# A hybrid decoder layer on eight cores: earlier halo rows, a sample output on four column tiles, last residuals from row buffers

## What was changed

- SP no longer waits for the first weight group before it issues the halo and sample rows; the loads of tile 1 wait for the first and second weight group (`X1GATE` 1, 1, 2, 2) instead of the second, second, second and fourth.
- `WORDER` has group 8 seventh, ahead of 2 and 7. The planner's numbers are new, and `START` and `BESIDE` list some projections and outputs in another order. `sgs`, the SiLU of the samples' gates, is planned later.
- The samples' output is one step: its 1024 columns are four parts of 256, each on its own 32-column tile of the array, at partitions 0, 32, 64 and 96 of one bank. DVE adds the residual part by part; the residual is loaded and the result stored in four DMAs each.
- The residuals of tile 3 are read from `xb0` to `xb3`, where its rows still lie; four loads of `xr` go. The last block is stored in two halves, each as soon as it is added.
- The copy `snu`, which writes into a buffer that the pooling history is read from, waits for the second step `hist` of PE.

```diff
--- before.py
+++ after.py
-TOOK = {"group": 1.43, "nrm": 0.25, "pp": 0.39, "xt": 0.06, "sc": 0.31, "pv": 0.5, "small": 0.17}
-LAG = {"z": 0.25, "nrm": 0.75, "ln": 0.02, "nq": 1.55, "pp": 3.8, "pp_out": 0.02, "out": 0.02, "xh": 1.43, "xt": 3.99,
-       "xe": 0.11, "sc": 0.02, "mk": 1.36, "ea": 0.08, "el": 0.71, "eb": 2.52, "mix": 3.33}
-BLOCKS = {0: (0.38, 4.3, 2.28, 4.51), 1: (0.04, 8.32, 3.06, 6.96), 2: (1.29, 6.62, 3.49, 6.66),
-          3: (-0.11, 5.43, 2.67, 5.01)}
-ROWS = {0: (0.88, 2.63), HALO: (12.65, 0.75), 1: (26.1, 4.22), SMP: (1.74, 1.73), 2: (4.69, 2.13), 3: (5.85, 9.03)}
-WORDER = [0, 3, 4, 5, 6, 1, 2, 7, 8]
-LANDED = [10.0, 13.9, 26.8, 33.0, 36.5, 41.5, 42.2, 42.9, 42.9]
-X1GATE = [2, 2, 2, 4]
-MISC = {"att0": 42.49, "pool0": 50.2, "snk": 14.87, "kt": 6.14, "hist": 19.77, "snu": 23.18, "spl": 26.35,
-        "spp": 31.53, "ssc": 24.66, "sgs": 1.44}
+TOOK = {"group": 1.43, "nrm": 0.25, "pp": 0.39, "xt": 0.06, "sc": 0.31, "pv": 0.5, "small": 0.16}
+LAG = {"z": 0.25, "nrm": 0.77, "ln": 0.02, "nq": 1.55, "pp": 3.8, "pp_out": 0.05, "out": 0.02, "xh": 1.54, "xt": 3.99,
+       "xe": 0.11, "sc": 0.02, "mk": 1.36, "ea": 0.08, "el": 0.79, "eb": 2.52, "mix": 3.33}
+BLOCKS = {0: (0.38, 4.3, 2.28, 4.58), 1: (0.04, 8.32, 3.06, 7.1), 2: (1.2, 6.62, 3.57, 6.66),
+          3: (0.1, 4.5, 2.67, 5.01)}
+ROWS = {0: (0.6, 1.5), HALO: (12.84, 0.46), 1: (26.58, 4.22), SMP: (1.75, 1.34), 2: (4.69, 1.97), 3: (5.74, 9.03)}
+WORDER = [0, 3, 4, 5, 6, 1, 8, 2, 7]
+LANDED = [9.9, 13.7, 27.9, 35.6, 36.5, 41.5, 42.8, 43.2, 43.3]
+X1GATE = [1, 1, 2, 2]
+MISC = {"att0": 42.49, "pool0": 50.2, "snk": 15.29, "kt": 6.14, "hist": 16.91, "snu": 23.18, "spl": 26.35,
+        "spp": 31.53, "ssc": 24.09, "sgs": 4.17}
...
+START = [(0, V), (0, Q0 + 1), (0, K), (HALO, K), (0, Q0), (HALO, V), (0, Q0 + 2), (0, Q0 + 3), (0, GA0), (0, GA0 + 2),
          (0, GA0 + 3), (0, GA0 + 1), (0, U0), (0, U0 + 1), (1, V), (1, K), (HALO, U0), (1, Q0), (0, U0 + 2),
-         (0, U0 + 3), (1, Q0 + 1), (0, GP0 + 2), (0, GP0 + 1), (0, GP0), (0, GP0 + 3), (1, Q0 + 2), (1, U0 + 2),
-         (1, Q0 + 3), (1, U0 + 3), (1, U0), (1, U0 + 1), (SMP, K)]
-
-BESIDE = {1: [V, K, None, Q0, None, Q0 + 1, None, U0, None, Q0 + 2, None, U0 + 3, U0 + 2, U0 + 1, None, None, Q0 + 3,
+         (0, U0 + 3), (1, Q0 + 1), (0, GP0), (0, GP0 + 2), (0, GP0 + 1), (0, GP0 + 3), (1, Q0 + 2), (1, U0 + 2),
+         (1, Q0 + 3), (1, U0 + 3), (1, U0 + 1), (1, U0), (SMP, K)]
...
@@ -221,9 +221,17 @@
-    if nh == 1:
+    if nh == 1 or (src, b) == (LAST, 3):
...
+def sample_output(line):
+    line.take_bank("out", SMP, 0, 1)
+    line.pe(1.2, "out", SMP, 0, 1)
+    line.on("DVE", line.now + LAG["out"], "out", SMP, 0, 1)
+    line.read_out(line.now + LAG["out"] + 1.2, "out", SMP, 0, 1)
+    line.on("SP", line.now + 1.5, "out", SMP, 0, 1)
...
-        if t == 2 and GA0 <= j < GA0 + 2:
-            output(line, SMP, 0, j - GA0)
+        if t == 2 and j == GA0 + 1:
+            sample_output(line)
...
@@ -726,19 +746,28 @@
-                    mx, rows = (mixTs, N) if src == SMP else (mixT[src % 2], 128)
                     bank = bank_of(("out", src, b, nh))
+                    if src == SMP:
+
+                        pe.wait_ge(s_mixs, 1)
+                        pe.wait_ge(s_dve, max(C.by_dve[("pp", src, g)] for g in range(4)))
+                        bank_free(pe, ("out", src, b, nh))
+                        for m in range(8):
+                            pe.wait_ge(s_wout[m], 16)
+                            for i in range(4):
+                                ins = h.matmul(bank[32 * i:32 * i + N, 0:256], mixTs[:, m, 0:N],
+                                               wout[:, m, i * 256:(i + 1) * 256], start=(m == 0), stop=(m == 7),
+                                               tile_position=(0, 32 * i))
+                        ins.then_inc(s_fill, 1)
+                        continue
...
-                        ins = h.matmul(bank[0:rows, :], mx[:, m, b * 128:b * 128 + rows],
+                        ins = h.matmul(bank[:], mixT[src % 2][:, m, b * 128:(b + 1) * 128],
                                        wout[:, m, nh * 512:(nh + 1) * 512], start=(m == 0), stop=(m == 7))
...
@@ -1027,13 +1056,23 @@
-                    dve.wait_ge(s_xr[m % 2], 16 * (m // 2 + 1))
+                    res, come, count = xr[m % 2], s_xr[m % 2], xr_count(m)
+                    if src == LAST:
+
+                        res, come, count = x_slot(XFIRST[LAST] + b)
+                    dve.wait_ge(come, count)
                     if m >= 2:
-                        dve.wait_ge(s_y[m % 2], 16 * (m // 2))
-                    h.tensor_tensor(out=ysb[m % 2][0:rows, nh * 512:(nh + 1) * 512], in0=bank_of(step)[0:rows, :],
-                                    in1=xr[m % 2][0:rows, nh * 512:(nh + 1) * 512], op=ALU.add).then_inc(s_dve, 1)
+                        dve.wait_ge(s_y[m % 2], y_count(m))
+                    if src == SMP:
+                        for i in range(4):
+                            q = slice(32 * i, 32 * i + N)
+                            ins = h.tensor_tensor(out=ysb[m % 2][q, 0:256], in0=bank_of(step)[q, 0:256],
+                                                  in1=xr[m % 2][q, 0:256], op=ALU.add)
+                        ins.then_inc(s_dve, 1)
+                        continue
+                    h.tensor_tensor(out=ysb[m % 2][:, nh * 512:(nh + 1) * 512], in0=bank_of(step)[:],
+                                    in1=res[:, nh * 512:(nh + 1) * 512], op=ALU.add).then_inc(s_dve, 1)
...
@@ -1052,6 +1091,7 @@
                     h.tensor_copy(out=ksf[:], in_=bank_of(step)[0:N, 0:128]).then_inc(s_dve, 1)
                 elif kind == "snu":
                     dve.wait_ge(s_fill, C.filled[step])
+                    dve.wait_ge(s_fill, C.filled[("hist", 1)])
                     h.tensor_copy(out=usf, in_=bank_of(step)[0:N, :]).then_inc(s_dve, 1)
...
             nmisc = 0
             for n in range(4):
                 h.dma_start(out=xb[n][:], in_=x_rows(n)).then_inc(s_xb[n], 16)
-            sp.wait_ge(s_win[WORDER[0]], 16)
             h.dma_start(out=ysb[0][:], in_=x_rows(XHALO)).then_inc(s_xo[0], 16)
             h.dma_start(out=ysb[1][0:N, :], in_=x_rows(XSMP)).then_inc(s_xo[1], 16)
...
-                elif kind == "out" and step[3] == 1:
+                        h.dma_start(out=xr[m][:], in_=out_parts(m)[0][0]).then_inc(s_xr[m], 16)
+                elif kind == "out" and step[1:3] == (LAST, 3):
+
+                    m = C.oblk.index((LAST, 3))
+                    half = slice(512 * step[3], 512 * step[3] + 512)
+                    sp.wait_ge(s_dve, C.by_dve[step])
+                    h.dma_start(out=out_parts(m)[0][1][:, half], in_=ysb[m % 2][:, half]).then_inc(s_y[m % 2], 16)
+                elif kind == "out":
                     m = C.oblk.index((step[1], step[2]))
-                    _, dst, rows = out_rows(m)
                     sp.wait_ge(s_dve, C.by_dve[step])
-                    h.dma_start(out=dst, in_=ysb[m % 2][0:rows, :]).then_inc(s_y[m % 2], 16)
-                    if m + 2 < len(C.oblk):
-                        x_src, _, rows = out_rows(m + 2)
-                        h.dma_start(out=xr[m % 2][0:rows, :], in_=x_src).then_inc(s_xr[m % 2], 16)
+                    for xo, dst, q in out_parts(m):
+                        h.dma_start(out=dst, in_=ysb[m % 2][q, 0:xo.shape[1]]).then_inc(s_y[m % 2], 16)
+                    if m + 2 < len(C.oblk) and C.oblk[m + 2][0] != LAST:
+                        for xo, _, q in out_parts(m + 2):
+                            h.dma_start(out=xr[m % 2][q, 0:xo.shape[1]], in_=xo).then_inc(s_xr[m % 2], 16)
```

More of the change, by code:

```diff
@@ L406, in __init__ @@
                 self.filled[("sx",)] = len(self.filled) + 1
-            if kind == "out" and st[3] == 0:
+            if kind == "out" and (st[3] == 0 or st[1] == SMP):
                 self.oblk.append((st[1], st[2]))
@@ L609, in hT_of, with xr_count, y_count @@
             return hTs if src == SMP else mixT[1] if src == HALO else hT[src % 2]
+        smp_out = C.oblk.index((SMP, 0))
+        assert C.oblk[-4:] == [(LAST, b) for b in range(4)]
+        def xr_count(m):
+            return 16 * (m // 2 + 1 + (3 if m % 2 == smp_out % 2 and m >= smp_out else 0))
+        def y_count(m):
+            return 16 * (m // 2 + (3 if m % 2 == smp_out % 2 and m > smp_out else 0))
         def kcol(t):
@@ L1029, in _ @@
                     m = C.oblk.index((src, b))
-                    rows = N if src == SMP else 128
                     dve.wait_ge(s_fill, C.filled[step])
-                    dve.wait_ge(s_xr[m % 2], 16 * (m // 2 + 1))
+                    res, come, count = xr[m % 2], s_xr[m % 2], xr_count(m)
+                    if src == LAST:
+                        res, come, count = x_slot(XFIRST[LAST] + b)
+                    dve.wait_ge(come, count)
                     if m >= 2:
-                        dve.wait_ge(s_y[m % 2], 16 * (m // 2))
```

(16 more changed lines are left out.)

10 lines of the change are left out of this document (3 added, 7 removed).

## The program it belongs to

```
z = rms(x, norm_w) @ w_in                 # 1024 -> 2304, columns: q 512 | k 128 | v 128 | g_a 512 | u 512 | g_p 512
q, k = rms(q, q_norm_w), rms(k, k_norm_w) # per head of 64
a = sink_attention(q, k, v, window=128)   # blocks of 128 queries see their own and the block before
p = w_pool applied to (mean of u over the last 2/4/8/16 positions - u), times pool_scale
y = x + concat(a * silu(g_a), p * silu(g_p)) @ w_out
```

## Baseline

| | |
|---|---|
| time, median of 3 runs (lowest to highest) | 289.83 us (288.94 to 290.47) |
| the profiled execution, its own time | 290.18 us |
| span of its slowest core, core 2 | 288.6 us |
| spans of the cores 0 to 7 | 284.6, 288.5, 288.6, 285.1, 288.2, 284.8, 287.6, 286.6 us |
| granted TensorE clock of the cores | 0.973 to 0.986 |
| busy, share of the span: PE, DVE, ACT, POOL | 90%, 55%, 58%, 29% |
| moved by DMA | 37.76 MB, mean 131 GB/s |

### Its profile

The page is one execution under the profiler, slowest core; times in us unless marked ns, Lnnn a source line. Parts: engine busy times, 40 slices in busy tenths (PEclk is TensorE's granted clock), DMA queues, the critical chain, the costliest instruction groups (busy, mean ns, idle before and its releaser), DMA issues.

```text
span 288.6 us, 5057 instructions; the slowest of 8 cores (284.6 to 288.6 us)
## 1 busy us (share of the span) xinstructions
PE 258.4 (90%) x1623; PEld 121.4 (42%) x1623; DVE 159.1 (55%) x234; ACT 166.4 (58%) x282; POOL 84.3 (29%) x84
## 2 busy tenths in 40 slices
PE   5283777999888999999999999999999999999984
PEld 1271333453333484455445344344533444433331
DVE  1740437338567765317978984314467744277662
ACT  4601789979798955277867443127776642554410
POOL 0700000007678785100135581000046370001220
PEclk9999699999999989999999998999999999999998
DMA  5999999590001999700430032043706350048555
GB/s 162 218 154 223 230 229 160 149 289 7 1 0 8 142 236 225 194 1 2 145 131 24 0 131 100 0 104 116 253 2 219 123 196 34 1 161 268 189 192 212
DMA packets 11690, 37.76 MB, mean 131 GB/s; under 512 B 1952, under 2 KB 2496, under 8 KB 11521
## 3 DMA queue, kind: packets, MB, share of 16 engines
q1 hardware_dynamic: 8111, 29.14, 30.6%
q0 software_dynamic: 3264, 8.00, 18.2%
q10 hardware_dynamic: 290, 0.30, 0.5%
HBM read 36.76 MB, written 11.21 MB: 166 GB/s over the span
## 4 chain that ended last, share of the span: by engine, by line
PE 69%; DMA 11%; ACT 8%; issue 5%; DVE 3%; POOL 2%; ACTq 0%; SPq 0%; DVEq 0%; POOLq 0%
PE B L672 33%; PE B L741 18%; DMA ysb<-xh 4%; PE BS L704 3%; DMA win<-w_in 3%; PE BDEN L720 2%; DMA xb<-xh 2%; ACT hn L836 2%; PE B L632 2%; PE B L667 2%; PE BPV L724 2%; PE B L682 2%; DMA xr<-xh 2%; ACT lnb L898 1%; PE B L653 1%
## 5 line engine op out<-in xcount | busy, mean ns | idle before, releaser
L672 PE MATMUL B<-hT,win 128*128 128x512 bf16 x544 | 128.6, 383 | 1.7 <-DVE hT L950 0.7
L672 PEld LDWEIGHTS B<-hT,win 128*128 128x128 bf16 x544 | 51.8, 99 | 63.2 <-issue 8.6
L741 PE MATMUL B<-wout,mixT 128*128 128x512 bf16 x256 | 60.3, 380 | 0.0
L1121 POOL TENSOR_TENSOR pta<-uT 128x527 f32<-128x527 f32 x16 | 19.3, 1203 | 111.5 <-ACT uT L876 54.0
L1132 POOL TENSOR_TENSOR mixT<-rden,sga 128x512 bf16<-128x512 f32 x16 | 22.3, 1394 | 69.5 <-DVE rden L1026 69.5
L907 ACT ACTIVATE PT<-BS 128x1024 bf16<-128x1024 f32 x32 | 32.7, 1020 | 15.9 <-PE BS L704 11.8
L1012 DVE TENSOR_TENSOR PT<-PT,cstf 128x1024 bf16<-128x1024 bf16 x32 | 24.9, 778 | 25.8 <-ACT PT L907 25.7
L741 PEld LDWEIGHTS B<-wout,mixT 128*128 128x128 bf16 x256 | 23.5, 98 | 29.2 <-issue 4.3
L1035 DVE TENSOR_TENSOR ysb<-B,xr 128x512 f32<-128x512 f32 (+1 forms) x34 | 23.3, 687 | 17.1 <-PE B L741 14.5
L943 DVE SCALAR_TENSOR_TENSOR hn<-xb,st,nwb_s 128x1024 bf16<-128x1024 f32 x16 | 22.1, 1383 | 8.6 <-ACT st L842 7.5
L886 ACT ACTIVATE sga<-B 128x512 f32<-128x512 f32 x16 | 9.3, 596 | 19.7 <-PE B L672 17.7
(11 more groups left out here) (122 smaller groups left out, 290.9 us busy)
## 6 DMA issues: line engine op xcount, KB each, us to landing
xb<-xh SPq DMA_DIRECT2D x16, 512.0 KB, 9.2
xr<-xh SPq DMA_DIRECT2D x16, 512.0 KB, 4.9
y<-ysb SPq DMA_DIRECT2D x16, 512.0 KB, 3.1
win<-w_in POOLq DMA_DIRECT2D x9, 512.0 KB, 22.2
wout<-w_out POOLq DMA_DIRECT2D x8, 256.0 KB, 11.9
nks<-ck SPq DMA_DIRECT2D x3, 256.0 KB, 5.0
nvs<-cv SPq DMA_DIRECT2D x3, 256.0 KB, 5.2
ysb<-xh SPq DMA_DIRECT2D x1, 512.0 KB, 10.8
```

What stands on the lines that cost most here:

```text
L672: ins = h.matmul(bank[:, 0:T], win[:, j, k, :], H[:, k, 0:T], start=(k == 0), stop=(k == 7))
L741: ins = h.matmul(bank[0:rows, :], mx[:, m, b * 128:b * 128 + rows], wout[:, m, nh * 512:(nh + 1) * 512], start=(m == 0), stop=(m == 7))
L1121: ins = h.tensor_tensor(out=dst[:, lo + sh:16 + TT], in0=src_ap[:, lo + sh:16 + TT], in1=src_ap[:, lo:16 + TT - sh], op=ALU.add)
```

## Measured

The kernel now needs 2.6% less time.

The changed kernel takes 282.54 us (median of 4 runs, 282.16 to 283.42), the kernel before 290.15 beside it: a ratio of 0.9735, with a 95% interval of 0.9712 to 0.9758. That is 7.6 us less; 8.5 were forecast. All three terms of the sum were off, one too high and two too low, so the total is nearer than the steps are, in part by luck. In some executions, whatever the kernel, the cores of one die or of both show a lower granted clock and take some per cent longer; the times and ratios here leave such executions out.

A forecast was written before the change was run, and what follows sets the result against it. PE was taken to set the pace from 60 us on, with startup held by the late halo load. Startup 6.3, sample output 2.0 and tail 0.2 sum to 8.5 us off 289.83: 281.3 us, range 277.9 to 284.5.

The forecast's parts named there:

- three terms of the sum: Forecast savings: startup 6.3 us, sample output 2.0 and tail 0.2, together 8.5.
- What bounds the kernel: From 60 us on PE sets the pace, so whatever reaches it earlier at 60 us comes out at the end.
- Rival C: POOL or ACT eats the startup shift between 60 and 126 us; only sample and tail gains remain, 287.6 us; chance 0.05.
- The halo load: Startup: without the wait the halo lands at 17 to 20 us instead of 27.5; startup saving taken as 6.3 us.
- V ends at 20.6: Startup on PE: tile 0's V ends at 20.6 us, where the next group began before the change.
- rival A: Startup: two DMA queues share evenly, second weight group lands at 25.9, startup gives 1.5 us, time 286.1; chance 0.12.
- 6.1 us earlier: Startup on ACT: the first logarithm of a projection comes at about 25.5 us instead of 31.63.
- PE no longer stands long enough to lose its clock: Startup: PE's half clock at 28 us goes, and products on that chain give back some 0.6 us.
- Rival B: Startup: ACT stands behind tile 1's rows, tile 1's V starts at 70.3 instead of 57.78, time 300.1 us; chance 0.05.
- The order of weights: Startup weight loads: the group moved ahead is needed not before 51 us, the eighth landing in time; otherwise PE would wait.
- The sample output: Samples' output on PE: four column tiles overlap, 3.5 us becomes 1.4; saving taken 2.0, ends 2.6 and a 0.2 loss.
- The tail: End of kernel: residual loads cost nothing as PE sets the end, half store slightly faster; saving 0.2 us, ends 0 and 1.

The follow-up runs named there:

- the three other runs with this startup: The changed kernel once more, with the sample output tile by tile, and with both tail edits undone: 282.39, 284.35 and 283.72 us.
- the second run: The changed kernel measured once more, unaltered, on the same chip as later variants: 282.39 us, ratio 0.9719 to the kernel before.

## Review

### Why the forecast held, and where its steps did not

**What bounds the kernel** held: PE rests 5.3 of 66 us from 52 us on and 1.1 of 119 behind that, about as before, and the shift ahead of 60 us came out at the weighted values within half a microsecond, of which falls of the clock are a part. Rival C is out.

**The halo load** was the largest part, as put: alone it is worth 4.4 us. It landed at 16.2, ahead of the 17 to 20 I gave. Three parts of this step failed.

- "V ends at 20.6": I took V as unmoved and charged the early halo to the second weight group alone. The first group shares the DMA engines with it too, and lands at 17.5 for 16.0 (medians). V of tile 0 starts 0.6 us later in the median; it is 2 us later on the profiled core, where the third block of tile 0 landed late besides (13.31). There V ends at 23.0, and the first logarithm comes at 27.18, not at 25.5. The 18.7 is the very number with which I began rival A; the rest of A did not come, as groups two to four landed 3.3, 4.3 and 4.5 us apart and not 7.2. The Trainium skill, "DMA: Bandwidth & Descriptors", section Queues, rings and completion order, has the queues take turns packet by packet; the delay of the first group agrees with turns, the later spacing does not agree with even shares of time.
- The first logarithm "6.1 us earlier": it is 4.5 earlier on the slowest core, and 4.9 in the median (30.1 to 25.2). My 31.63 was the row of the slowest core, 1.5 us behind the median of the eight; the slowest core of the changed kernel is 2.0 behind its median too, so what makes a core slow was not taken out by the edit.
- "PE no longer stands long enough to lose its clock": it does, at 38 to 44 us, through several stands of 0.5 to 1.2 us in work that is narrow besides. Kept busy there, it kept its clock and gained 1.45 us. The low level at 28 us did go, on all eight cores, but the 0.6 counted for that is more than used up by this later fall of 1.7 us on six to eight of them.

Together: 5.1 for 6.3, and 3.9 to 4.0 in the three other runs with this startup. Tile 1's rows were not late: ScalarE takes the first 5.5 and the third 5.9 us earlier (medians 37.76 to 32.23, 45.23 to 39.29). Rival B is out. The order of weights cost PE nothing: behind the first two groups it waits for none.

**The sample output** gave more than the 2.0 taken: the step itself went from 3.5 to 1.0, 2.5 us, and the whole stretch is 2.95 shorter like for like; 0.3 of the rest is the wait for masks in tile 3, below. I had a rate for tiny matmuls as a floor (0.042 each); 32 of 256 columns run at 0.031. The end that I had from the pairs on two tiles, 0.9, was the right one. The Trainium skill, "TensorE: Matmul & The Clock Gate", Part 3, section Measured speedup vs the span model, has 2.38 times for three column tiles; here four give 3.5 / 1.05 = 3.3. Weight loads that all show, as the prediction weighed them, are not there; by its reckoning the step would have stayed at 3.5 with them. (The ban that it cites stands in the section Restrictions and Gotchas of that page of the Trainium skill.)

**The tail** is 0.7 for 0.2. The half store gives 0.6, where I had "a few tenths". That the residuals cost nothing was right of the kernel before; in the new order, whose last 52 matmuls run without a rest, the load would not have been hidden. Masks in tile 3 stall PE 0.5 us for 0.8, which I had taken as nothing.

So the startup was forecast 1.2 to 2.4 too high, sample output and tail some 1.4 too low. That they nearly cancel is luck. What the second run adds: the parts move by 1 us against each other, as falls of the clock come and go, while the total stays.

### What to carry to other kernels

Before a wait ahead of a load is taken away, charge every transfer that shares the DMA engines with it from then on, those that come sooner too, and take a shift from the median of the cores, not from the slowest core's row. A new order has to be tried without the earlier landing that it comes with: here it lost 1.9 us of startup alone, most of it in one more fall of the clock. A load that is hidden now has to be looked at again in the order that the change makes, as the same change may take its cover away.

### What was not expected of the hardware

- Where a fall of the clock is prevented, others can take its place: six to eight cores had one at 34 to 60 us and none with PE kept busy there, but then two had one at 86 us, where no kernel without that work had any. A busy PE alone does not prevent a fall: 136 matmuls of 16 columns kept PE busy without a pause, and the clock fell behind them on 6 of 8 cores before. With four of 512 columns in between it fell on none, but in the changed kernel, without these four, it fell on none and on one of eight too, so what decides it is open.
- 56 instructions more on PE, 80 to 90 us ahead, made PE stand 1.9 to 3.0 us at a place in the code where nothing was waited for, on all eight cores of both kernels that had them.
- Four column tiles of 32 overlap in full: 32 matmuls of 256 columns take 1.0 us in turns and 2.4 us tile by tile, and even tile by tile 24 of them start in twos.
